# The branch over the crowded experts' code two experts earlier, and the last two down weights loaded last

## The edit

On all engines the branch over the code for crowded experts moves from the last expert to a place two experts earlier: on TensorE it now stands between `expert_out(28)`, which ends the loop, and `expert_in(30)`, and waits for the `h` of expert 29 instead of 31. Behind it, expert 31 gets the order of the loop: `expert_in(31)` now comes before `expert_down(30)`. SyncE now loads gate and up of 30, takes its branch, loads gate and up of 31, and then the two down weights. The code for crowded experts uses the next three slots of the ring. The instructions outside the branch, and the bytes that are loaded, stay the same in number.

```diff
--- before.py
+++ after.py
@@ -294,9 +294,11 @@
                                              (S["pv_done"], 4) if m < 7 else (S["resid_ps"], 8 + m - 4)))
                         load(n, src)
 
-                def expert_loads(e, r):
+                def expert_loads(e, r, parts=(0, 1, 2)):
 
                     for k, src in enumerate(expert_srcs(L, e)):
+                        if k not in parts:
+                            continue
                         used = ("gu_done", "gu_done", "down_done")[k]
                         sp.wait_ge(S[used], NE * L + e - 2)
                         load(EXP_BASE[L] + 3 * r + k, src)
@@ -304,26 +306,28 @@
                     for r in range(3):
                         e = sp.snap(i * 3 + 3 + r)
                         expert_loads(e, r)
-                for e in (30, 31):
-                    expert_loads(e, e % 3)
+                expert_loads(30, 0, (0, 1))
 
                 sp.wait_ge(S["offs_ready"], L + 1)
                 most = sp.value_load(mxi[0:1, 0:1], min_val=0, max_val=SEQ)
                 with sp.If(most > WIN):
                     v = ovf[L]
-                    sp.wait_ge(S["down_done"], NE * L + NE - 1)
+                    sp.wait_ge(S["down_done"], NE * L + NE - 3)
 
                     def again(e):
                         srcs = expert_srcs(L, e)
                         if not (type(e) is int and e == 0):
                             sp.wait_ge(v["down"], e * (NWIN - 1))
                         for k, src in enumerate(srcs):
-                            dst = ring[:, slot_of(EXP_BASE[L] + k), :].rearrange("p (k c) -> p k c", k=src.shape[1])
+                            dst = ring[:, slot_of(EXP_BASE[L] + 3 + k), :].rearrange("p (k c) -> p k c", k=src.shape[1])
                             sp.dma_start(dst, src).then_inc(v[("gate_in", "up_in", "down_in")[k]], 16)
                     again(0)
                     with sp.Fori(1, NE) as e:
                         again(sp.snap(e + 0))
                     sp.wait_ge(v["down"], NE * (NWIN - 1))
+                expert_loads(31, 1, (0, 1))
+                expert_loads(30, 0, (2,))
+                expert_loads(31, 1, (2,))
             for t in range(NT):
                 for h in range(2):
                     sp.wait_ge(S[("x_half", "x_ready")[h]], 6 + t + 1)
@@ -400,17 +404,21 @@
                     return lambda: pool.tensor_copy(xw, xsT[:, :, bass.ds(off, WIN)]).then_inc(s, 1)
 
                 window(1, S["xw_ready"])()
-                with pool.Fori(2, NE) as e:
+                with pool.Fori(2, NE - 2) as e:
                     copy = window(e, S["xw_ready"])
                     pool.wait_ge(S["gu_done"], e + NE * L)
                     copy()
-                pool.wait_ge(S["gu_done"], NE * (L + 1))
+                pool.wait_ge(S["gu_done"], NE * L + NE - 2)
                 most = pool.value_load(mxi[0:1, 0:1], min_val=0, max_val=SEQ)
                 with pool.If(most > WIN):
                     with pool.Fori(0, NE) as e:
                         for w in range(1, NWIN):
                             window(e + NE * w, ovf[L]["xw"])()
                             pool.wait_ge(ovf[L]["gu"], e * (NWIN - 1) + w)
+                window(NE - 2, S["xw_ready"])()
+                copy = window(NE - 1, S["xw_ready"])
+                pool.wait_ge(S["gu_done"], NE * L + NE - 1)
+                copy()
 
 
         @block.tensor
@@ -826,21 +834,13 @@
                         expert_down(i * 3 + (r - 1), r - 1, i)
                         expert_turn(i * 3 + r)
                         expert_out(i * 3 + (r - 1))
-                expert_in(30, 30, 0)
-                expert_down(29, 29, 0)
-                expert_turn(30)
-                expert_out(29)
-                expert_down(30, 30, 0)
-                expert_in(31, 31, 0)
-                expert_turn(31)
-                expert_out(30)
-
-                pe.wait_ge(S["h_ready"], NE * (L + 1))
+
+                pe.wait_ge(S["h_ready"], NE * L + NE - 2)
                 most = pe.value_load(mxi[0:1, 0:1], min_val=0, max_val=SEQ)
                 with pe.If(most > WIN):
                     v = ovf[L]
-                    wg, wu = [ring[:, slot_of(EXP_BASE[L] + k), :].rearrange("p (k c) -> p k c", k=KT) for k in range(2)]
-                    wd = ring[:, slot_of(EXP_BASE[L] + 2), :].rearrange("p (k c) -> p k c", k=4)
+                    wg, wu = [ring[:, slot_of(EXP_BASE[L] + 3 + k), :].rearrange("p (k c) -> p k c", k=KT) for k in range(2)]
+                    wd = ring[:, slot_of(EXP_BASE[L] + 5), :].rearrange("p (k c) -> p k c", k=4)
                     with pe.Fori(0, NE) as e:
                         for n in ("gate_in", "up_in", "down_in"):
                             pe.wait_ge(v[n], e * 16 + 16)
@@ -855,6 +855,14 @@
                             pe.wait_ge(v["y_evac"], c)
                             pe.wait_ge(v["sel"], c)
                             scatter(v["out"], extra=True)
+                expert_in(30, 30, 0)
+                expert_down(29, 29, 0)
+                expert_turn(30)
+                expert_out(29)
+                expert_in(31, 31, 0)
+                expert_down(30, 30, 0)
+                expert_turn(31)
+                expert_out(30)
                 expert_down(31, 31, 0)
                 expert_out(31, end=True)
 
@@ -1084,13 +1092,10 @@
                 act.wait_ge(S["sc_out"], (NE - 1) * L + 1)
                 down_out(1)
                 gated(2)
-                with act.Fori(3, NE - 1) as e:
+                with act.Fori(3, NE - 2) as e:
                     gate_up_out(e)
                     down_out(e - 1)
                     gated(e)
-                down_out(NE - 2)
-                gate_up_out(NE - 1)
-                gated(NE - 1)
                 most = act.value_load(mxi[0:1, 0:1], min_val=0, max_val=SEQ)
                 with act.If(most > WIN):
                     v = ovf[L]
@@ -1103,6 +1108,10 @@
                             silu(hT2, v["silu"])
                             act.wait_ge(v["down"], c)
                             fn(yw, bank[6][:, :], ACT.Copy).then_inc(v["y_evac"], 1)
+                for e in (NE - 2, NE - 1):
+                    gate_up_out(e)
+                    down_out(e - 1)
+                    gated(e)
                 down_out(NE - 1)
 
             mixer0()
@@ -1538,22 +1547,24 @@
                     dve.wait_ge(s_eq, eq_done)
                     v.tensor_tensor(sel, eq[0], eq[1], ALU.add).then_inc(s, 1)
 
-                def expert(e, last=False):
+                def expert_h(e):
                     dve.wait_ge(S["silu_done"], e + (NE * L + 1))
                     times_up(hT, S["h_ready"])
-                    if not last:
-                        dve.wait_ge(S["sc_out"], e + (NE - 1) * L)
-                        select(0, e, S["eq_done"], e * 2 + (2 * NE * L + 2), S["sel_ready"])
+
+                def expert_sel(e):
+                    dve.wait_ge(S["sc_out"], e + (NE - 1) * L)
+                    select(0, e, S["eq_done"], e * 2 + (2 * NE * L + 2), S["sel_ready"])
 
                 select(0, 0, S["eq_done"], 2 * NE * L + 2, S["sel_ready"])
-                with dve.Fori(1, NE - 1) as e:
-                    expert(e)
-                expert(NE - 1, last=True)
+                with dve.Fori(1, NE - 3) as e:
+                    expert_h(e)
+                    expert_sel(e)
+                expert_h(NE - 3)
 
                 most = dve.value_load(mxi[0:1, 0:1], min_val=0, max_val=SEQ)
                 with dve.If(most > WIN):
                     vo = ovf[L]
-                    dve.wait_ge(S["sc_out"], (NE - 1) * (L + 1))
+                    dve.wait_ge(S["sc_out"], NE - 3 + (NE - 1) * L)
                     with dve.Fori(0, NE) as e:
                         for w in range(1, NWIN):
                             c = e * (NWIN - 1) + w
@@ -1561,8 +1572,11 @@
                             dve.wait_ge(vo["silu"], c)
                             times_up(hT2, vo["h"])
                             dve.wait_ge(vo["out"], c)
-                dve.wait_ge(S["sc_out"], (NE - 1) * (L + 1))
-                select(0, NE - 1, S["eq_done"], 2 * NE * (L + 1), S["sel_ready"])
+                expert_sel(NE - 3)
+                expert_h(NE - 2)
+                expert_sel(NE - 2)
+                expert_h(NE - 1)
+                expert_sel(NE - 1)
 
             mixer0()
             dve.wait_ge(S["consts_loaded"], 16)
```

## The program it belongs to

```python
for layer in range(DEPTH):
    x = _layernorm(DN_ALPHA * x + mixers[layer](x), *norms1[layer])
    x = _layernorm(DN_ALPHA * x + _hier_moe(x, *moes[layer]), *norms2[layer])

def expert_block(args):
    xb, eb = args
    h = jax.nn.silu(xb @ w_gate[eb]) * (xb @ w_up[eb])   # 1024 -> 512, twice
    return h @ w_down[eb]                                # 512 -> 1024
...
y = jnp.zeros((T, D), x.dtype).at[tok_s].add(ys[dest] * w_s[:, None].astype(x.dtype))
```

## The kernel as it stood

| | before |
|---|---|
| time, median of 3 | 1315.6 us (1315.47 to 1316.13) |
| the profiled execution's own time | 1315.54 us |
| span of the profiled execution | 1313.8 us |
| TensorE (PE) busy | 1202.6 us, 92% |
| VectorE (DVE) busy | 284.0 us, 22% |
| ScalarE (ACT) busy | 241.5 us, 18% |
| GpSimd (POOL) busy | 78.3 us, 6% |
| DMA | 444.95 MB, mean 339 GB/s |
| chain that ended last | PE 62%, DMA 30%, DVE 3%, ACT 2%, issue 2% |
| mean granted TensorE clock | 0.984 |

### One profiled run, no edit

The page is one execution under the profiler, slowest core; times in us unless marked ns, Lnnn a source line. Parts: engine busy times, 40 slices in busy tenths (PEclk is TensorE's granted clock), DMA queues, the critical chain, the costliest instruction groups (busy, mean ns, idle before and its releaser), DMA issues.

```text
span 1313.8 us, 14217 instructions
## 1 busy us (share of the span) xinstructions
PE 1202.6 (92%) x5380; PEld 552.3 (42%) x5380; DVE 284.0 (22%) x758; ACT 241.5 (18%) x486; POOL 78.3 (6%) x118
## 2 busy tenths in 40 slices
PE   7999999999988998895999799999999998899895
PEld 6867633333333333332446447733333333333331
DVE  3425211111111111113134834211111111111113
ACT  1301211111111111111124632111111111111111
POOL 0000000000000000000001430000000000000000
PEclk9999999999999999997999998999999999999998
DMA  9954478999999999999933025378999999999990
GB/s 358 415 227 160 182 328 359 428 429 429 428 428 429 428 429 428 429 422 378 248 146 124 0 99 227 153 328 359 429 429 429 429 428 429 429 429 428 429 429 36
DMA packets 49489, 444.95 MB, mean 339 GB/s; under 512 B 4000, under 2 KB 8320, under 8 KB 24880
## 3 DMA queue, kind: packets, MB, share of 16 engines
q1 hardware_dynamic: 47728, 439.43, 81.5%
q0 software_dynamic: 1584, 5.04, 1.1%
q10 hardware_dynamic: 144, 0.02, 0.0%
HBM read 443.43 MB, written 1.05 MB: 338 GB/s over the span
## 4 chain that ended last, share of the span: by engine, by line
PE 62%; DMA 30%; DVE 3%; ACT 2%; issue 2%; SPq 1%; POOL 0%; DVEq 0%; ACTq 0%
DMA ring<-in_l_expert_w_up 29%; PE bank L733 21%; PE bank L744 10%; PE bank L504 5%; PE bank L442 4%; PE bank L473 4%; PE bank L753 4%; PE bank L722 2%; PE bank L427 1%; PE bank L715 1%; PE bank L464 1%; ACT work L1068 1%; PE bank L734 1%; PE bank L626 1%; SPq L238 1%
## 5 line engine op out<-in xcount | busy, mean ns | idle before, releaser
L733 PE MATMUL bank<-ring,work 128*64 128x512 f32 x1024 | 452.1, 594 | 51.8 <-DMA ring<-in_l_expert_w_up 51.8
L734 PE MATMUL bank<-ring,work 128*64 128x512 f32 x1024 | 452.9, 595 | 0.0
L733 PEld LDWEIGHTS bank<-ring,work 128*64 128x64 f32 x1024 | 135.3, 137 | 344.2 <-issue 330.8
L744 PE MATMUL bank<-ring,work 128*64 128x512 f32 x512 | 234.0, 600 | 9.7 <-issue 9.7
L745 PE MATMUL bank<-ring,work 128*64 128x512 f32 x512 | 234.1, 600 | 0.0
L1064 ACT ACTIVATE work<-bank 128x512 f32<-128x512 f32 x62 | 67.1, 1083 | 596.7 <-PE bank L734 596.7
L1513 DVE TENSOR_TENSOR work<-work,bank 128x256 f32<-128x256 f32 x64 | 26.9, 421 | 654.5 <-ACT work L1060 654.4
L753 PE MATMUL bank<-work 64*128 64x512 f32 x512 | 127.2, 615 | 9.4 <-DVE work L1539 2.2
L734 PEld LDWEIGHTS bank<-ring,work 128*64 128x64 f32 x1024 | 135.3, 137 | 0.0
L744 PEld LDWEIGHTS bank<-ring,work 128*64 128x64 f32 x512 | 70.3, 139 | 152.0 <-issue 150.5
L400 POOL COPY work<-work 128x512 f32 x62 | 38.2, 616 | 878.5 <-PE bank L734 797.8
(11 more groups left out here) (237 smaller groups left out, 768.2 us busy)
## 6 DMA issues: line engine op xcount, KB each, us to landing
ring<-in_l_expert_w_gate SPq DMA_DIRECT2D x64, 2048.0 KB, 27.6
ring<-in_l_expert_w_up SPq DMA_DIRECT2D x64, 2048.0 KB, 31.6
ring<-in_l_expert_w_down SPq DMA_DIRECT2D x64, 2048.0 KB, 23.6
ring<-in_l_w_in SPq DMA_DIRECT2D x9, 2048.0 KB, 20.0
ring<-in_l_w_out SPq DMA_DIRECT2D x2, 2048.0 KB, 20.5
ring<-in_l_w_out SPq DMA_DIRECT2D x8, 512.0 KB, 18.3
ring<-in_l_w_in SPq DMA_DIRECT2D x2, 1024.0 KB, 8.8
work<-in_l_ln_g POOLq DMA_DIRECT2D x4, 512.0 KB, 8.8
```

What stands on the lines that cost most here:

```text
L733: mm(bank[4][0:64, :], window[:, k, :], wg[:, k, :], start=(k == 0), stop=(k == KT - 1))
L734: last = mm(bank[4][64:128, :], window[:, k, :], wu[:, k, :], start=(k == 0), stop=(k == KT - 1))
L744: mm(bank[6][0:64, :], hin[:, k, :], wd[:, k, 0:512], start=(k == 0), stop=(k == 3))
```

## Measured

Run time stayed within half a per cent, down by 0.28%.

| | before | after |
|---|---|---|
| time, median of 10 | 1315.38 us (1310.19 to 1316.36) | 1310.99 us (1308.78 to 1313.34) |
| ratio after to before, 95% interval | | 0.9972 (0.9960 to 0.9984), that is 3.7 us less (2.1 to 5.3) |
| span of the profiled execution | 1313.8 us | 1308.2 us |
| TensorE busy | 1202.6 us | 1201.2 us |
| mean granted clock | 0.984 | 0.984 |

The account below looks back on a forecast made before the run. The DMA stream was taken to bound the kernel until expert 31's weights are in, then TensorE and its hand-overs. Savings of 9.4 and 6.6 us less costs of 6.6 and 5.9 gave 3.5 us, so 1312.1 us (1307.5 to 1317.5).

Parts of the forecast that it names:

- the idle time and slow clock at the branch that leave the end of each layer: At each layer's end: removes the branch gap, 6.24 us in layer 0 and 3.42 in layer 1, plus 2.0 slow clock.
- what comes back before expert 30: Before expert 30: the gap less 1.6 us idle anyway, plus 2.0 slow clock; costs 6.6 us (layer 0), 5.9 (layer 1).
- The gap's length under a full stream: Before expert 30 in layer 1: beside 427 GB/s the branch gap takes 5.5 us rather than 3.4.
- the way to the other side: Before expert 30, both layers: fetching code behind full DMA takes 10 us, ending at 1320.4 us; chance of slower 0.18.
- The slow clock behind the gap: Behind the branch gap: 2.0 us saved at the last down product, 2.0 us paid again before expert 30.
- The order of expert 31: At each layer's end: expert 31 in the loop's order hides ScalarE's copy and saves about 1.2 us.
- The order of the loads adds nothing: At each layer's end: reordered loads gain nothing, as the last down weight still lands before it is read.

## Review

### Why the prediction was right in sum, and where its terms were off

The forecast was 1312.1 us, 3.5 less than before, by a small net of two large terms: the idle time and slow clock at the branch that leave the end of each layer against what comes back before expert 30. Measured were 1310.99 us, 3.7 less by the ratio 0.9972 (2.1 to 5.3). In the two profiled executions the ends of the layers themselves, from the landing of expert 30's up weight to the first statistics of the layer norm, gave 2.02 us. The mechanism was right; that the sum came within 0.2 us of the measured gain was in part luck.

**The main cause is the order of expert 31's products, not the moved branch.** With gate and up of expert 31 ahead of expert 30's down product, ScalarE copies gate and up out while TensorE multiplies, instead of letting it stand. Off the chain of waits go that copy (1.05 us) and the turn behind it (0.66); on it comes the copy of expert 30's down product (0.61). From expert 29's scatter to the end of expert 30's that took 13.14 us where it took 14.17 and 14.16: 1.0 us in each layer, in every kernel with the new order. With both orders changed and the branch left alone the kernel was 2.4 us faster (ratio 0.9982, 0.9971 to 0.9992). With the branch moved alone it was the same within noise (0.9992, 0.9982 to 1.0002); that interval leaves room for a gain of up to 2.4 us, and it is the sum in the traces, below, that puts the branch at about nothing. No run changed the products' order alone with the branch at its old place.

**The branch costs as much where it went.** By the forecast's terms moving it would gain 1.6 us in layer 0 and lose 0.5 in layer 1. Leaving the end saved the gap (6.24 us in layer 0, 3.42 in layer 1) and the slow last down product behind it (5.49 and 5.38 us against 3.63 without a gap): 8.10 and 5.17 us. Before expert 30 the gap was 6.0 us in both layers. The wait for weights that it covers is 1.5 us, so 4.47 and 4.40 remained, and the products behind it, gate and up of expert 30 and down of 29, which take 10.56 us where there is no branch, took 13.37 and 12.19: 2.81 and 1.63 more. That is 7.28 and 6.03 us back. So moving the branch gained 0.8 us in layer 0 and lost 0.9 in layer 1, nothing in all; with 1.0 from the order in each this makes 1.8 and 0.2, and the traces show 1.86 and 0.16. With the branches, the value loads ahead of them and the code they jump over left out, both ends fell to 31.93 us and the kernel to 1298.06 us. So the branches cost 13.3 us in the changed kernel's ends, and 13.3 in those of the kernel before as well (15.35, less 2.05 for the order).

**The gap's length under a full stream: right, a little short.** The forecast took 5.5 us in layer 1, between layer 0's 6.2 with DMA traffic and layer 1's 3.4 without. It was 6.0. Of the way to the other side, 10 us behind a full stream, nothing came: the eleven gaps with traffic beside them lasted 5.7 to 6.3 us. That the traffic is the reason is shown by the kernel before with loads added beside its old branch: 3.42 us became 6.15 with 425 GB/s moving. The packets show where it waits: in each of the 14 gaps measured one packet of 16 KB of the queue kind "instruction" moves, and the product starts 2.6 to 3.0 us after that packet does. The packet itself starts 0.4 to 0.6 us into the gap with the DMA engines quiet, and 3.1 to 3.6 us into it beside 385 to 427 GB/s. If that packet is what TensorE waits for, the value load ahead of the branch has at most 0.6 us of the quiet gap. The Trainium skill, page "Runtime: NRT & Kernel Launch", section "Instruction fetch mechanics", says that a taken branch whose target isn't held by the engine has to fetch it by DMA before it goes on. The trace agrees, with one such packet in each gap and 20 in all instead of 23 in the kernel without the branch; which engine a packet is for it does not show.

**The slow clock behind the gap: mis-sized.** The forecast took 2.0 us at both places. Before expert 30 it was 2.8 and 1.6 us in the changed kernel, and between 1.6 and 2.8 behind all six such gaps measured (mean 2.3); at the end between 0.1 and 2.8 (mean 1.9 of eight), and 1.86 and 1.75 in the kernel before. There the 2.0 was high because it was taken against 3.4 us for expert 29's down product, which runs straight on from other products; at full clock behind a scatter the last one takes 3.63. Behind 13 of the 14 gaps the granted clock fell to 0.50, which is 1.2 GHz, against 1.00 ahead of them; once, behind a gap of 3.4 us, it stayed at 1.00. When it falls and when it rises again moves this term by up to 2.7 us, more than the ends of the layers gained. The Trainium skill, page "TensorE: Matmul & The Clock Gate", Part 1, says that the low rate is the default and that activity releases it. The trace agrees: no slow stretch is left in the ends where the idle time at the branch is gone.

**The order of expert 31: right, a little high** (1.2 forecast, 1.0 measured). **The order of the loads adds nothing: right beside the new order of products,** and the last weights did land before they were read; the changed kernel with the old order of loads took 1311.43 us (ratio to before 0.9985 against 0.9972, intervals overlapping). Taken alone it isn't free: with the old order of products, expert 30's down weight came 1.5 us late in each layer, and the kernel was 2.1 us slower (0.1 to 4.1). So loads in that order need the products in the new one. The other way round is shown only behind the moved branch, where the new order of products with the old loads waited for no weight.

So the forecast gave 2.8 and 0.7 us for the two layers where 1.9 and 0.2 came, 2.0 us against 3.5, and the measured sum was nearer than that since some time was gained elsewhere. In the profiled pair 2.12 us of that lie ahead of layer 0's end, where the code does the same in both: over all eight profiled kernels that landing falls into two groups, 570.0 to 570.5 us with no slow clock ahead of it and 571.6 to 572.1 with a short one near 121 us; these two were one of each. Another 1.45 us lie between the two ends, where the kernels spread from 648.4 to 650.75 us and follow the granted clock near 811 us, in code that all share: from 805 to 825 us it is 0.83 in the two over 650 us, the kernel before among them, 0.91 in the five from 648.9 to 649.4, the changed kernel among them, and 1.00 in the one without a branch, at 648.4. Whether a part of the 1.7 us between the measured 3.7 and the 2.0 of the ends belongs to the change stays open: 2.0 lies just below the lower bound of the interval (2.1 to 5.3), and no run isolates the rest.

### What to carry to other kernels

A branch over code that isn't run is not free: here it cost 3.4 us of idle TensorE in a quiet moment and about 6 us beside a full DMA stream, plus some 2 us of slow clock behind it. Moving it into a stretch that waits for weights hides only as much as that wait is long (1.5 us here), and the rest is only made good if TensorE has waits further on to catch up in, which it had not here; price the gap by the DMA traffic of the new place, not of the old one. Where a pipeline runs empty, keep the order of its loop to the last item (the next product between a result and its use), and move the loads only together with the products that read them.

### What the runs showed of the hardware

- The same branch, at the same place in the code, took 3.42 us with 5 GB/s of DMA traffic and 6.15 us with 425 GB/s. In the changed kernel, at another place, it was 6.0 us in both layers.
- In each of 14 gaps at the branch one packet of 16 KB of the kind "instruction" moves. It starts 0.4 to 0.6 us into the gap beside 5 GB/s and 3.1 to 3.6 us into it beside 385 to 427 GB/s, and the next product starts 2.6 to 3.0 us after it either way. The traffic delays the start of the packet, not what follows it.
- After an idle gap of 3.4 us the last down product lasted 5.38, 5.39 and 3.69 us in three kernels that are alike from there on, against 3.63 behind no gap. After gaps of about 6.2 us it lasted 5.5 to 6.4 us. One profile isn't enough to size that term.
- Executions of one kernel spread over 2 to 7 us (1310.02 to 1317.13 for the kernel before in one group), where the change moved 3.7. The granted clock in code that the change doesn't touch differs from execution to execution: 0.94 or 1.00 from 100 to 130 us, and 0.83, 0.91 or 1.00 from 805 to 825.
